# Attention: the next scores before the value products, two steps ahead, with three probability tiles

## What was changed

PE issues the scores of two steps at the start, and from then on `qk(n + 2)` ahead of `pv(n)`. Both wait for the exponential of step n. There are three PP instead of two, and the exponential of step n waits for the value products of step n-3 instead of n-2. The number of SB stays at two. FCW and FCB are no longer held through the whole program: they get space in phase 3 and are loaded there, behind the first attention rows, with a semaphore that ACT and DVE wait on before the first tap.

```diff
-        FCW = sbT("FCW", [128, 44, 3]); FCB = sbT("FCB", [128, 44])
...
-                      (TRI, tri), (MKH, mkh), (FCW, fcw), (FCB, fcb), (N2G, n2g), (MIXG, mixg))
+                      (TRI, tri), (MKH, mkh), (N2G, n2g), (MIXG, mixg))
...
-            PP = [sb("PP%d" % i, [128, 1024], BF16) for i in range(2)]
+            PP = [sb("PP%d" % i, [128, 1024], BF16) for i in range(3)]
...
-                                    ins = e.matmul(ob[:, qh, 0:65], lhsT=PP[n % 2][:, col:col + 128], rhs=vx[:, jp * 4 + tt, :],
+                                    ins = e.matmul(ob[:, qh, 0:65], lhsT=PP[n % 3][:, col:col + 128], rhs=vx[:, jp * 4 + tt, :],
                                                    start=False, stop=jp == i and tt == 3)
...
                     qk(0)
+                    qk(1)
                     for n in range(total):
-                        if n + 1 < total:
-                            qk(n + 1)
+                        if n + 2 < total:
+                            qk(n + 2)
                         pv(n)
...
-                        if n >= 2:
-                            e.wait_ge(pv_ok, n - 1)
+                        if n >= 3:
+                            e.wait_ge(pv_ok, n - 2)
                         w = 896 if jp == i else 1024
-                        e.activation(out=PP[n % 2][:, 0:w], in_=SB[n % 2][:, 0:w], func=AF.Exp, scale=0.125).then_inc(p_ok, 1)
+                        e.activation(out=PP[n % 3][:, 0:w], in_=SB[n % 2][:, 0:w], func=AF.Exp, scale=0.125).then_inc(p_ok, 1)
...
+            FCW = sb("FCW", [128, 44, 3]); FCB = sb("FCB", [128, 44])
...
                     attn(0)
+                    e.dma_start(out=FCW[:], in_=fcw).then_inc(fc_in, 16)
+                    e.dma_start(out=FCB[:], in_=fcb).then_inc(fc_in, 16)
...
+                    e.wait_ge(fc_in, 32)
                     for q in range(NP):
```

More of the change, by code:

```diff
@@ L1151, in pv @@
                             for tt in range(32):
-                                ins = e.matmul(ob[0:NH, 0, 0:65], lhsT=PP[n % 2][:, tt * 32:(tt + 1) * 32], rhs=vx[:, jp * 32 + tt, :],
+                                ins = e.matmul(ob[0:NH, 0, 0:65], lhsT=PP[n % 3][:, tt * 32:(tt + 1) * 32], rhs=vx[:, jp * 32 + tt, :],
                                                start=jp == 0 and tt == 0, stop=jp == 1 and tt == 31)
@@ L1330, in build @@
             at_in = sem("at_in"); lr_in = sem("lr_in")
+            fc_in = sem("fc_in")
             hl_in = sem("hl_in")
```

## The computation

```python
top_v, top_i = lax.top_k(gate, n_sel)            # n_sel = 3 past blocks
blk_idx = jnp.concatenate([top_i, own], axis=-1) # and the own block
...
s = jnp.einsum('bhqd,bhqnkd->bhqnk', qc, kg).astype(jnp.float32) * scale
mask = valid[..., None] & (k_pos <= q_pos[:, None, None])
s = jnp.where(mask, s, -jnp.inf)
p = jax.nn.softmax(s.reshape(B, H, Q_CHUNK, -1), axis=-1).reshape(s.shape)
return jnp.einsum('bhqnk,bhqnkd->bhqd', p.astype(vg.dtype), vg)
```

## The kernel as it stood

| what | value |
|---|---|
| time, median of 3 (lowest, highest) | 3615.8 us (3609.11, 3704.25) |
| profiled execution: its time, its span | 3609.3 us, 3607.8 us |
| spans of the eight cores | 3588.9 to 3607.8 us |
| busy: PE, PEld, ACT, DVE, POOL | 79%, 50%, 66%, 45%, 17% |
| exponentials: busy, idle of ACT before them | 1095.5 us, 227.6 us |
| granted PE clock (share of full), 1072 to 1110 us | 0.67 |
| the same, 1110 to 1240, 1240 to 1400, 1400 to 2397 us | 1.00, 0.93, 0.96 |

### One profiled run, no edit

The page is one execution under the profiler, slowest core; times in us unless marked ns, Lnnn a source line. Parts: engine busy times, 40 slices in busy tenths (PEclk is TensorE's granted clock), DMA queues, the critical chain, the costliest instruction groups (busy, mean ns, idle before and its releaser), DMA issues. The chain is left out here.

```text
span 3607.8 us, 75985 instructions; the slowest of 8 cores (3588.9 to 3607.8 us)
## 1 busy us (share of the span) xinstructions
PE 2859.1 (79%) x26151; PEld 1817.1 (50%) x26151; DVE 1624.2 (45%) x3842; ACT 2388.9 (66%) x3399; POOL 623.5 (17%) x830
## 2 busy tenths in 40 slices
PE   3577676777728788787777878768999999999998
PEld 1234333333315555555555555535666666666665
DVE  1466665666632131222111110316666666666665
ACT  0677787777738787878897878864455545554554
POOL 0122323223210000000111000001222222222222
PEclk8798888988959999989999989989999999999999
DMA  8212212121043223132424110310110011001100
GB/s 250 91 60 74 80 53 75 59 71 60 30 88 79 40 73 67 47 65 89 99 65 117 34 32 31 113 47 22 51 48 33 33 51 48 33 33 51 48 13 24
DMA packets 154577, 223.62 MB, mean 62 GB/s; under 512 B 11232, under 2 KB 118368, under 8 KB 152864
## 3 DMA queue, kind: packets, MB, share of 16 engines
q1 hardware_dynamic: 149856, 210.32, 20.1%
q0 software_dynamic: 4352, 8.46, 0.9%
HBM read 166.18 MB, written 52.58 MB: 61 GB/s over the span
## 5 line engine op out<-in xcount | busy, mean ns | idle before, releaser
L1191 ACT ACTIVATE PP<-SB 128x1024 bf16<-128x1024 f32 x1104 | 1095.5, 1011 | 227.6 <-PE SB L1139 100.5
L1528 ACT ACTIVATE ACC<-PU,FCB,FCW 128x256 f32<-128x256 f32 x704 | 395.4, 564 | 567.0 <-PE PU L1437 565.2
L1437 PE MATMUL PU<-HT,WUP 128*128 128x258 bf16 x5632 | 731.4, 274 | 47.3 <-DVE ACC L1610 39.1
L1437 PEld LDWEIGHTS PU<-HT,WUP 128*128 128x128 bf16 x5632 | 533.8, 98 | 260.3 <-issue 114.3
L1133 PE MATMUL SB<-HEAD 96*128 96x256 bf16 x4096 | 657.2, 281 | 4.5 <-issue 4.5
L1165 PE MATMUL OB<-HEAD,PP 128*128 128x65 bf16 x8576 | 458.9, 197 | 222.6 <-ACT PP L1191 214.1
L1165 PEld LDWEIGHTS OB<-HEAD,PP 128*128 128x128 bf16 x8576 | 360.0, 99 | 436.3 <-issue 433.0
L1605 DVE SCALAR_TENSOR_TENSOR ACC<-PU,FCW,ACC 128x256 f32<-128x256 f32 x704 | 336.8, 483 | 401.2 <-ACT ACC L1528 400.8
L1216 DVE RECIPROCAL RD<-OB 128x2 f32<-128x2 f32 x128 | 21.8, 171 | 965.1 <-PE OB L1165 860.7
L1680 POOL TENSOR_TENSOR ACTT<-ACC 128x256 bf16<-128x256 f32 x352 | 256.1, 727 | 903.2 <-ACT ACC L1532 900.8
L1133 PEld LDWEIGHTS SB<-HEAD 96*128 96x128 bf16 x4096 | 335.3, 100 | 40.2 <-issue 5.0
(11 more groups left out here) (197 smaller groups left out, 3229.2 us busy)
## 6 DMA issues: line engine op xcount, KB each, us to landing
X<-xs SPq DMA_DIRECT2D x16, 2048.0 KB, 9.6
STG<-w_up SPq DMA_DIRECT2D x22, 1024.0 KB, 5.9
STG<-w_ada SPq DMA_DIRECT2D x16, 1024.0 KB, 8.8
XD<-xs SPq DMA_DIRECT2D x16, 1024.0 KB, 5.0
out<-XD SPq DMA_DIRECT2D x16, 1024.0 KB, 4.9
STG<-w_down SPq DMA_DIRECT2D x11, 1024.0 KB, 5.0
WIS<-w_in SPq DMA_DIRECT2D x8, 1280.0 KB, 13.3
WAS<-w_ada SPq DMA_DIRECT2D x4, 2048.0 KB, 11.3
```

The lines of the kernel that those rows point to most:

```text
L1191: e.activation(out=PP[n % 2][:, 0:w], in_=SB[n % 2][:, 0:w], func=AF.Exp, scale=0.125).then_inc(p_ok, 1)
L1437: ins = e.matmul(PU[n % 3][:, 0:258], lhsT=WUP[:, kc, lo:lo + 128], rhs=HT3[q % 2][:, kc, :], start=kc == 0, stop=kc == 7)
L1528: e.activation(out=ACC[k % 3][:, half, :], in_=PU[n % 3][:, 0:256], func=AF.Identity, scale=FCW[:, mm, 0:1], bias=FCB[:, mm:mm + 1]).then_ ...
```

## Expected

A loop through ACT and PE was taken to pace the attention phase. Full steps saving 117 us and diagonal steps 32 us sum to 149 us, with moved loads under 2 us, so 3465 us, range 3420 to 3520.

## Timing with the edit

Faster: a run takes 4.1% less time than it did.

The changed kernel took 3463.4 us (median of 4, lowest 3461.1) where the kernel before took 3613.4 us beside it. The ratio is 0.9587, with a 95% interval of 0.9565 to 0.9608: about 150 us less, 4.1%. The profiled execution after took 3461.1 us, its span is 3459.6 us on core 5, the same core as before.

The account below looks back on a forecast made before the run.

Parts of the forecast that it names:

- mechanism: Attention phase: a loop through ACT and PE paces steps; moving value products, 0.25 us, out makes two steps 1.91 us.
- Full steps: Attention phase, 976 full steps: each was to save 0.12 us, 117 us in all.
- the pace at full clock: Attention phase: an estimated 0.96 us a step after the change, against 1.077 for each exponential before.
- the loop, 1.18 a step: Attention phase at 1.2 GHz: scores take 1.05 us, making the loop 1.18 us a step.
- Diagonal steps: Attention phase, 127 cases idling ACT for 100.5 us: each loses 0.25 of its 0.79 us, 32 us saved.
- The idle time before the narrow scores: Attention phase: of 36.0 us nearly all is the first head's load and stays.
- The moved weights of the convolution: Loads of FCW and FCB, long before the first tap: should cost under 2 us.
- The way to no gain: Attention phase: PE held at 1.2 GHz throughout, 1439 us replacing 1323, about 3730 total; slower by over 2% had chance 0.02.
- the union of their busy time: ACT in the attention phase: 1104 exponentials of mostly 1.024 us overlap a little, union 1095.5 us, so ACT can follow.

## Review

### Why the prediction was right

The forecast was 3465 us, 3420 to 3520; the kernel took 3463.4. It was right in mechanism, and its terms nearly so; that it came within 2 us is luck, as the terms below show.

**The main cause.** A score buffer is refilled as soon as the exponential has read it, instead of after the value products too. Before, exponential n, value products n, scores n+2 and exponential n+2 made a loop, and two steps could not be quicker than it. With the value products behind the scores they leave the loop, provided that a third probability tile keeps the exponential two steps on from waiting for them. At full clock two steps went from 2.17 us to 1.92. The kernel before, two steps apart (its timeline; value products, then scores):

```profile
2161.29 0.41 PE L1165 MATMUL OB<-HEAD,PP 128*128 128x65 bf16 x8 [0.21 <-ACT PP L1191]
2161.54 0.60 PE L1133 MATMUL SB<-HEAD 96*128 96x256 bf16 x4
...
2163.46 0.41 PE L1165 MATMUL OB<-HEAD,PP 128*128 128x65 bf16 x8 [0.21 <-ACT PP L1191]
```

The 0.25 us between 2.17 and 1.92 is the time from the first value product to the first scores, 2161.29 to 2161.54. Four small extra products (0.12 us) put in front of the scores cost 64 us and made two steps 2.03 us; the same four behind the scores left the 1.92 as it was and cost 23 us. That shows the loop, not PE's amount of work, to be what paced the steps at full clock. Nor is the gain one of the clock: in 100 us at a granted 1.00, ACT ran 90 exponentials before and 102 after, which over 1104 steps makes some 140 us, an estimate.

**Both halves are needed.** With the new order and two tiles the kernel took 0.9859 of the time before, about a third of the gain, because ACT then waited for the value products that free its tile (142.9 us of idle time, 123.5 + 19.4) and two steps took 2.11 us. With three tiles and the old order it took 0.9988 (0.9957 to 1.0019): nothing. What the one brings depends on the other, so the two parts' effects do not add up: some 51 us and 4 us (of 3611, inside its interval) alone, 150 together.

**The terms.** Full steps were to save 117 us, 0.12 for each of 976. They saved 103.7: the pace at full clock was right to 0.01 us (0.96 a step), but it does not hold everywhere. PE still stood for DVE for 32.3 us in 11 places, and where the granted clock was 0.50 a step took 1.30 us. For that clock the forecast reckoned the loop, 1.18 a step; what set the pace there was PE's own work, its scores (0.84) and value products (0.46). Diagonal steps were to save 32 us, 0.25 of 0.79 each in 127 cases. They saved 40.5: 117 of them now wait, 0.50 us each. The idle time before the narrow scores (those of the 32 extra rows), about 30 us of it the first head's load, was to stay: 36.0 us before, 35.9 after. The two misses lean opposite ways, so the sum of 149 us against 145.7 in the phase is better than its parts. (Taken from 3615.8 us, 149 leaves 3467; the forecast wrote 3465.)

**The smaller points.** The moved weights of the convolution were to cost under 2 us. No cost is seen: after the last exponential's start the kernel takes 2.3 us less than before, and the kernel with three tiles, old order and moved weights took 0.9988 of the time before. The way to no gain, a PE held at 1.2 GHz by the new rhythm, did not come: the granted clock of the attention phase was 0.95 before and 0.97 after.

**How ACT can take a step in 0.96 us with exponentials of 1.02.** Back to back they overlap, as the prediction read from the union of their busy time. On the timeline of the kernel after:

```profile
1249.38 1.94 ACT L1191 ACTIVATE PP<-SB 128x1024 bf16<-128x1024 f32 x2 [0.28 <-PE SB L1132]
```

Two take 1.94 us, 0.11 less than twice 1.024. So ACT alone would need about 0.92 us a step, an estimate from this pair (1.94 - 1.024), and the loop at 0.96 is close above that. The Trainium skill, "ScalarE: Activation LUTs", section "What ACT_TABLE_LOAD costs", puts the overlap of activations back to back at about 93 ns; this pair shows 0.11 us.

### What to carry to other kernels

Where two engines pass two buffers back and forth, write down the loop that one buffer goes round (fill, handover, read, handover) and divide by the number of buffers: it can set the pace though the busier engine looks nearly full (here nine exponentials of 1.024 us took 9.69 us before the change, gaps of some 0.06 us). Put into that loop only what refills the buffer, and move other work of the same engine behind it; then look for the next buffer which ties that work back in, here the probability tile, since the order without the third tile brought a third of the gain and the tile without the order none. An engine that works in order also holds up the refill when the work behind it waits for a third engine, as PE did here for DVE.

### What the runs showed of the hardware

Four small products behind the scores of each full step cost 23 us in all, yet PE took them in with hardly a change to a full-clock stretch in which its products already counted as busy for 88% of the time: from 2000 to 2100 us on core 5 PE's busy time went from 88.28 to 97.14 us of 100 while ACT went from 96.33 to 95.62 and from 102 exponentials to 101. The windows view of the kernel after and of the one with these products (PE, PEld, DVE, ACT, POOL busy, granted clock, DMA share, GB/s):

```profile
2000.00:2100.00 100.00, 88.28 (x1233) 71.16 (x1232) 8.35 (x54) 96.33 (x102) 6.51 (x9) 1.00 0.03 8
```

```profile
2000.00:2100.00 100.00, 97.14 (x1592) 81.70 (x1589) 8.35 (x54) 95.62 (x101) 6.51 (x9) 1.00 0.03 9
```

A PE at 88% is thus not a PE without room. The Trainium skill, "Trainium Kernel Development and Optimization", section "Performance Expectations", calls the busy time of matmuls a bad metric for how close a kernel is to roofline, because they are pipelined; that a PE at 88% took in this work agrees.

In a loop of two steps some 0.3 us are neither the exponential (1.024) nor PE's work between two exponentials (0.85 with the value products, 0.60 for the scores alone): 2.17 - 1.024 - 0.85 = 0.30 before and 1.92 - 1.024 - 0.60 = 0.30 after. By this sum the two handovers, from ACT to PE and back, are together 14% to 16% of the loop.
